# One phase for position products, prompt compression, gates and masks in a hybrid decoder step

## What was changed

The work of `weigh_positions`, `compress_prompt` and `prepare_attention` is in one phase, `compress_prompt`. TensorE turns the prompt rows out of the projected rows (`kv_a`), which are the weights of 64 products with a strided view of the identity; the reload from DRAM is gone. The position products go first for keys, then for values, and each step waits for the one before it. The two halves of the weights arrive in that order too. The masks are loaded and the gates made in this phase, and ScalarE and VectorE split the first four cache chunks at its end; the attention phase no longer does that. Stretches are left out at "...".

```diff
-        rows = m.v_hg[:].rearrange("p i f -> p (i f)")[:, 0:PAIRS * 2 * width].rearrange(
-            "p (s c k n) -> p s c k n", s=PAIRS, c=2, k=KVH)
+        rows = m.prompt_rows[:].rearrange("p (s c k n) -> p s c k n", s=PAIRS, c=2, k=KVH)
+        position = sb("position_products", [P, 2, HID])
...
+        product_bank = (m.bank[4], m.bank[5], m.bank[0], m.bank[1])
         @block.sync
         def _(sp):
+            sp.dma_start(m.pos[:], m.dram["cmp_pos"]).then_inc(pos_in, 16)
+            for c in range(2):
+                for l in range(2):
+                    sp.dma_start(m.w1[c][:, l], m.dram["cmp_w1"][:, c, l]).then_inc(w1_in[c], 16)
+            sp.dma_start(m.table[:], m.dram["page_table"]).then_inc(table_in, 16)
             sp.dma_start(m.dram["gated"], m.gate_b[:]).then_inc(gate_saved, 16)
+            for target, source in ((m.w2_k, "cmp_w2_k"), (m.w2_v, "cmp_w2_v")):
+                sp.dma_start(target[:], m.dram[source]).then_inc(w2_in, 16)
+            sp.wait_ge(table_in, 16)
+            sp.wait_ge(m.rows_stored, 8 * 16)
+            sp.wait_ge(turned, 4)
             for q in range(QUADS):
                 load_raw(sp, m, q)
+            for target, source in zip(m.masks, ("causal_add", "window_add", "near_add", "cmp_keep")):
+                sp.dma_start(target[:], m.dram[source]).then_inc(masks_in, 16)
+            sp.wait_ge(masks_in, 16 * len(m.masks))
             sp.wait_ge(gate_saved, 16)
         @block.tensor
         def _(pe):
-            for c in range(2):
-                for k in range(KVH):
-                    for s in range(PAIRS):
-                        last = nc.tensor.transpose(m.bank[2 * c + k][:, s * n_half:(s + 1) * n_half],
-                                                   m.row_halves[:, 2 * c + k, 2 * s:2 * s + 2].rearrange("n s d -> n (s d)"),
-                                                   m.identity[0:n_half, 0:n_half])
-                    last.then_inc(turned, 1)
-            pe.wait_ge(rows_kept, 4)
+            for a in range(2 * KVH):
+                out = m.bank[a][:].rearrange("p (s n) -> p s n", s=PAIRS)
+                for i in range(QT):
+                    for j in range(2):
+                        last = nc.tensor.matmul(out[j * HEAD:(j + 1) * HEAD, :, i * 8:(i + 1) * 8],
+                                                m.kv_a[:, i, a * HEAD:(a + 1) * HEAD],
+                                                m.identity[:].rearrange("t (n s j) -> t j s n", s=PAIRS, j=2)[:, j],
+                                                start=True, stop=True)
+                last.then_inc(turned, 1)
             for u in range(UNITS):
                 c, f = u // 2, u % 2
+                if not f:
+                    pe.wait_ge(rows_kept, 2 * (c + 1))
+                    pe.wait_ge(w1_in[c], 2 * 16)
                 for l in range(2):
                     for s in range(PAIRS):
-                        last = nc.tensor.matmul(m.bank[u][:, l * 256:l * 256 + width],
+                        last = nc.tensor.matmul(product_bank[u][:, l * 256:l * 256 + width],
...
+            for c in range(2):
+                pe.wait_ge(weighted, 2 * PAIRS * (c + 1))
+                for f in range(2):
+                    last = nc.tensor.matmul(m.bank[6 + c][:, f:f + 1], position[:, c, f * P:(f + 1) * P],
+                                            m.mean_weights[:, 0:1], start=True, stop=True)
+                last.then_inc(bias_done, 1)
+            pe.wait_ge(w2_in, 2 * 16)
...
+            def weigh_position(c):
+                dve.wait_ge(w1_in[c], 2 * 16)
+                for n in range(2 * PAIRS):
+                    l, s = n // PAIRS, n % PAIRS
+                    w1, pos = m.w1[c][:, l, s], m.pos[:, c, l, s:s + 1]
+                    if n == 0:
+                        last = nc.vector.tensor_scalar(position[:, c], w1, pos, None, ALU.mult)
+                    else:
+                        dve.wait_ge(weighted, 2 * PAIRS * c + n)
+                        last = nc.vector.scalar_tensor_tensor(out=position[:, c], in0=w1, scalar=pos,
+                                                              in1=position[:, c], op0=ALU.mult, op1=ALU.add)
+                    last.then_inc(weighted, 1)
+            def scale_bias(c):
+                dve.wait_ge(bias_done, c + 1)
+                nc.vector.tensor_scalar(m.hidden_bias[:, 2 * c:2 * c + 2], m.bank[6 + c][:, 0:2], float(DM), None,
+                                        ALU.mult).then_inc(bias_ready, 1)
+            def half_sum(u):
+                dve.wait_ge(high_kept, u + 1)
+                nc.vector.tensor_tensor(before[:, u % 2],
+                                        product_bank[u][:, 0:width].rearrange("p (k n) -> p k n", k=KVH),
+                                        high[:, :, 1:n_half + 1], ALU.add).then_inc(sum_ready, 1)
             nc.vector.memset(high[:], 0.0).then_inc(zeroed, 1)
             nc.vector.memset(m.kc_prompt[:], 0.0).then_inc(zeroed, 1)
             nc.vector.memset(m.vc_prompt[:], 0.0).then_inc(zeroed, 1)
-            for c in range(2):
-                for k in range(KVH):
-                    dve.wait_ge(turned, 2 * c + k + 1)
-                    nc.vector.tensor_copy(rows[:, :, c, k],
-                                          m.bank[2 * c + k][:].rearrange("p (s n) -> p s n", s=PAIRS)).then_inc(rows_kept, 1)
-            for u in range(UNITS):
-                dve.wait_ge(high_kept, u + 1)
-                nc.vector.tensor_tensor(before[:, u % 2], m.bank[u][:, 0:width].rearrange("p (k n) -> p k n", k=KVH),
-                                        high[:, :, 1:n_half + 1], ALU.add).then_inc(sum_ready, 1)
-            dve.wait_ge(product_done, UNITS)
-            for l in range(2):
+            for a in range(2 * KVH):
+                dve.wait_ge(turned, a + 1)
+                nc.vector.tensor_copy(rows[:, :, a // 2, a % 2],
+                                      m.bank[a][:].rearrange("p (s n) -> p s n", s=PAIRS)).then_inc(rows_kept, 1)
+            dve.wait_ge(pos_in, 16)
+            weigh_position(0)
+            weigh_position(1)
+            half_sum(0)
+            half_sum(1)
+            scale_bias(0)
+            for l in (1, 0):
                 dve.wait_ge(weights_high, l + 1)
                 nc.vector.tensor_tensor(m.w1_low[0][:, l], m.w1[0][:, l], m.w1_high[0][:, l].bitcast(F32), ALU.subtract)
+                if l:
+                    half_sum(2)
+                    half_sum(3)
+                    scale_bias(1)
+            dve.wait_ge(gate_saved, 16)
+            for i in range(QUADS):
+                dve.wait_ge(chunk_high, i + 1)
+                nc.vector.tensor_tensor(chunk_of(m.rows_low, i), m.raw[i], chunk_of(m.rows_high, i).bitcast(F32),
+                                        ALU.subtract)
         @block.scalar
         def _(act):
             act.wait_ge(zeroed, 3)
-            for c in range(2):
+            nc.scalar.activation(m.gates[:], m.kv_b[:, 0:QT, 256:280], ACT.Sigmoid)
+            def weight_high(c):
+                act.wait_ge(w1_in[c], 2 * 16)
                 for l in range(2):
                     nc.scalar.activation(m.w1_high[c][:, l], m.w1[c][:, l], ACT.Copy).then_inc(weights_high, 1)
-            for u in range(UNITS):
+            def keep_high(u):
                 act.wait_ge(product_done, u + 1)
-                part = m.bank[u][:, 256:256 + width].rearrange("p (k n) -> p k n", k=KVH)
+                if u:
+                    act.wait_ge(sum_ready, u)
+                part = product_bank[u][:, 256:256 + width].rearrange("p (k n) -> p k n", k=KVH)
                 nc.scalar.activation(high[:, :, 0:n_half], part, ACT.Copy).then_inc(high_kept, 1)
+            def silu(u):
                 act.wait_ge(sum_ready, u + 1)
+                act.wait_ge(bias_ready, u // 2 + 1)
                 nc.scalar.activation(hidden[:, u // 2, u % 2], before[:, u % 2], ACT.Silu,
                                      bias=m.hidden_bias[:, u:u + 1]).then_inc(hidden_ready, 1)
+            weight_high(0)
+            weight_high(1)
+            keep_high(0)
+            keep_high(1)
+            silu(0)
+            silu(1)
+            keep_high(2)
+            keep_high(3)
+            for q in range(QUADS):
+                act.wait_ge(m.page_in[q], 16 * CHUNK)
+                nc.scalar.activation(chunk_of(m.rows_high, q), m.raw[q], ACT.Copy).then_inc(chunk_high, 1)
+            silu(2)
+            silu(3)
             act.wait_ge(blocks_done, 1)
...
-def prepare_attention(nc, m):
...
@@ -1317,7 +1391,8 @@
         @block.sync
         def _(sp):
             for i in range(QUADS, QUADS * STEPS):
-                sp.wait_ge(chunk_split, i - QUADS + 1)
+                if i >= 2 * QUADS:
+                    sp.wait_ge(chunk_split, i - 2 * QUADS + 1)
                 load_raw(sp, m, i)
                 if i == QUADS * 2:
                     sp.wait_ge(zeroed, 2)
@@ -1379,7 +1454,8 @@
```

(85 more changed lines are left out.)

## The program it belongs to

```python
def compress_kv(kv, pos, w1, w2):
    halves = kv[:, :n_half * 16].reshape(B, n_half, 16, 2, N_KV_HEADS, HEAD_DIM)
    h_lo = einsum('bnschd,csdf->bnchf', halves + posh[0][:, :, None, :], w1h[:, 0])
    h_hi = einsum('bnschd,csdf->bnchf', halves + posh[1][:, :, None, :], w1h[:, 1])
    hid = silu(h_lo[:, :-1] + h_hi[:, 1:])
    return einsum('bnchf,cfd->bnchd', hid, w2)

proj = rms_norm(h, norm_mix) @ w_in
gate_a = sigmoid(gate_a)                      # one for each branch and head
kv_blocks = compress_kv(kvc_all, cmp_pos, cmp_w1, cmp_w2)
o_cmp, p_cmp = compressed_attention(q_a, kv_blocks, qpos)
o_nsa = gate_a[:, :, 0] * o_cmp + gate_a[:, :, 1] * o_slc + gate_a[:, :, 2] * o_win
```

## Baseline

| | |
|---|---|
| median of 3 runs | 2195.67 us (2191.34 to 2197.66) |
| the profiled execution: time, span | 2192.83 us, 2191.0 us |
| PE busy | 1981.4 us (90%) |
| DVE busy | 986.8 us (45%) |
| ACT busy | 684.6 us (31%) |
| mean granted TensorE clock | 0.96 |
| 520 to 540 us: PE busy, DMA | 0.00 us; 333 and 225 GB/s in its two halves |
| 570 to 580 us: PE busy, granted clock | 2.08 us, 0.50 |

### Its profile

How to read it: one execution, slowest core, us unless ns; L and a number is a source line. 1 busy time by engine, 2 the same in 40 slices (tenths; PEclk the granted TensorE clock), 3 DMA queues, 4 the chain that set the end, 5 groups by cost and what they waited for, 6 DMA issues and landing times. The chain is left out here.

```text
span 2191.0 us, 36693 instructions
## 1 busy us (share of the span) xinstructions
PE 1981.4 (90%) x13849; PEld 1807.9 (83%) x13849; DVE 986.8 (45%) x2156; ACT 684.6 (31%) x1466; POOL 50.4 (2%) x89
## 2 busy tenths in 40 slices
PE   3997999895799999998878999999999999999885
PEld 3985878774678888885558999999999999999885
DVE  6213753334455555555645443332333223336545
ACT  4211511311445445454523333310112101214442
POOL 2000000000000000000000000000000000000000
PEclk9998999997899999999978999999999999999998
DMA  3110012325211112203353111111111111111112
GB/s 120 38 39 20 0 49 67 96 90 158 73 47 43 40 54 84 59 20 85 103 192 117 38 48 48 48 39 48 48 47 44 43 48 48 38 39 41 55 45 80
DMA packets 117239, 133.70 MB, mean 61 GB/s; under 512 B 16297, under 2 KB 97218, under 8 KB 116042
## 3 DMA queue, kind: packets, MB, share of 16 engines
q1 hardware_dynamic: 107722, 124.42, 18.1%
q10 hardware_dynamic: 9408, 7.88, 1.1%
HBM read 120.91 MB, written 15.53 MB: 62 GB/s over the span
## 5 line engine op out<-in xcount | busy, mean ns | idle before, releaser
L326 PE MATMUL banks<-normed_high,dense_high 128*128 128x344 f32 x1248 | 400.6, 321 | 13.9 <-DVE ple_result L2394 11.2
L327 PE MATMUL banks<-normed_low,dense_high 128*128 128x344 f32 x1248 | 398.6, 319 | 0.0
L328 PE MATMUL banks<-normed_high,dense_low 128*128 128x344 f32 x1248 | 398.6, 319 | 0.0
L308 ACT ACTIVATE dense_high<-dense_raw 128x1024 fp32r<-128x1024 f32 (+2 forms) x91 | 89.2, 981 | 524.2 <-PE banks L328 493.7
L326 PEld LDWEIGHTS banks<-normed_high,dense_high 128*128 128x128 f32 x1248 | 234.5, 188 | 16.9 <-DVE ple_result L2394 13.2
L326 PE MATMUL banks<-xn_high,dense_high 128*128 128x344 f32 x720 | 233.4, 324 | 11.5 <-DVEq L312 11.5
L327 PEld LDWEIGHTS banks<-normed_low,dense_high 128*128 128x128 f32 x1248 | 234.4, 188 | 0.2
L328 PEld LDWEIGHTS banks<-normed_high,dense_low 128*128 128x128 f32 x1248 | 234.6, 188 | 0.0
L327 PE MATMUL banks<-xn_low,dense_high 128*128 128x344 f32 x720 | 232.1, 322 | 0.0
L328 PE MATMUL banks<-xn_high,dense_low 128*128 128x344 f32 x720 | 232.0, 322 | 0.0
L1353 PE MATMUL banks<-cache_high,compress_w_high 128*128 128x256 f32 x512 | 152.6, 298 | 12.6 <-DVE cache_low L1606 12.6
(11 more groups left out here) (365 smaller groups left out, 3557.5 us busy)
## 6 DMA issues: line engine op xcount, KB each, us to landing
dense_raw<-in_w_gate_up SPq DMA_DIRECT2D x44, 512.0 KB, 3.8
kv_a<-in_cache_cmp SPq DMA_DIRECT2D x256, 64.0 KB, 1.8
key_slot<-in_slc_k SPq DMA_DIRECT2D x128, 64.0 KB, 1.9
dense_raw<-in_w_down SPq DMA_DIRECT2D x16, 512.0 KB, 3.5
value_slot<-in_slc_v SPq DMA_DIRECT2D x80, 64.0 KB, 1.8
x_chunk<-in_x SPq DMA_DIRECT2D x8, 516.0 KB, 3.7
h<-in_x SPq DMA_DIRECT2D x1, 4128.0 KB, 13.7
out_y<-result SPq DMA_DIRECT2D x8, 516.0 KB, 3.0
```

The costliest lines, as they stand in the source:

```text
L308: self.nc.scalar.activation(self.high[:, s, 0:n], self.raw[:, s, 0:n], ACT.Copy).then_inc(self.high_ready[s], 1)
L326: self.nc.tensor.matmul(out, self.high[:, s, k], high[:, k, cols(g)], start=k == 0, stop=False)
L327: self.nc.tensor.matmul(out, self.high[:, s, k], low[:, k, cols(g)], start=False, stop=False)
L328: last = self.nc.tensor.matmul(out, self.low[:, s, k], high[:, k, cols(g)], start=False, stop=k == n - 1)
```

## Timing with the edit

Run time went down by 1.1%.

The changed kernel takes 2169.92 us (median of 4 runs, 2168.75 to 2171.9); beside it the kernel before took 2194.19 us (4 runs, 2191.34 to 2197.66). The ratio is 0.989, with a 95% interval of 0.9877 to 0.9904: 24.3 us or 1.1% faster, where 2174 us had been forecast. The profiled spans are 2167.0 and 2191.0 us.

What follows compares the result with a forecast made beforehand. The stretch before the first cache product was taken as bound by VectorE's chain; that product moves from 577.9 to 555.5, 22 us saved, giving 2174 us, between 2169 and 2181.

Steps and rivals of the forecast that it cites:

- the prompt products: TensorE in the merged phase: 128 products, 16.2 us, run beside VectorE's position steps from 528 to 545.
- the reload of the prompt rows: Between last projection and first cache product: the reload from DRAM was listed as removed from the path, with no separate size.
- The turning: TensorE, ahead of the weights' arrival at about 528.1: 64 small products take about 7.3 us, as 32 turnings took 3.6.
- The strongest case for the other side: Strided reads make each of 64 turning products take 0.6 us instead of 0.11; time about 2205 us; slower given 0.02.
- VectorE's chain: VectorE in the merged phase: the longest chain, 32 position steps each waiting for the one before, 16.5 us, to 544.6.
- The tail: After the position steps end at 544.6: sums, bias, activation, weight remainders and cache splits; cache product starts at about 555.5.
- the one for sums, bias and activation: Directly after the position steps: sums, bias and sigmoid-weighted activation take about 2 us, an estimate.
- The other pieces: Rest of the tail: two weight remainders of 2.3 us, two sums between them (1.2 us), four cache splits (about 2.5 us).
- The first splits: First four cache splits, 574.7 to 577.9, leave the attention phase's path; four splits in the tail cost about 2.5 us.

## Afterwards

### Why the prediction was right in its time, though some of its steps missed

**The main cause.** The gain of 24.3 us is waiting time between the last projection and the first cache product. Counted from the first load issued there, this stretch shrank in the profiled executions from 58.2 to 34.7 us, 23.5 us less, while what follows it took 1613.1 and 1613.0 us. The largest part is that TensorE's prompt products now run while VectorE makes the position products. With the products held back until the position steps were done, the stretch was 16.9 us longer, 51.6 us, and the kernel took 2186.4 us. The second part is the phase for masks and gates: put back, it made the stretch 6.2 us longer and the kernel took 2175.7 us. These two are 23.1 us together. That this is near the whole is in part cancelling, as the lines of the kernel before show (start us, busy us):

```profile
528.59 11.96 DVE L2169 SCALAR_TENSOR_TENSOR position_products<-compress_w,pos,position_products 128x256 f32<-128x256 f32 x30
...
547.39 16.17 PE L1127 MATMUL banks<-v_hg,compress_w 128*128 128x128 f32 x128 [0.78 <-DVE v_hg L1151]
...
564.13 4.48 DVE L1160 TENSOR_TENSOR compress_w_low<-compress_w,compress_w_high 128x2048 fp32r<-128x2048 f32 x2
```

Off the path are the prompt products (16.2 us), the bias and the turning between the position steps and the products (540.5 to 547.4, 6.8 us), and the phase for masks and gates (568.6 to 574.7, 6.1 us): 29.1 us. Against them the weights came 0.9 us later in the phase, the position steps took 16.2 us where two overlapped chains had taken 12.5, and the remaining tail was 0.9 us longer: 5.6 us. That leaves the 23.5.

**The reload was not on the path, yet had to go.** The prediction named the reload of the prompt rows among the things taken off the path. This step was mis-stated. The new turning and the merged phase were tried one at a time:

| stretch up to the first cache product, us | rows reloaded | rows turned from the projected ones |
|---|---|---|
| separate phases | 58.2 | 60.0 |
| merged phase | 50.4 | 34.7 |

Alone, the new turning costs 1.8 us, and the kernel took 2198.0 us against 2195.5. In the merged phase it is worth 15.8 us, and with the reload kept there the kernel took 2185.5 us. Before, the reload's traffic ended near 540 us, while VectorE was still on its position steps until 540.5, so it was hidden. Once the other work no longer stands behind the position phase, the reload is what everything waits for: kept, it gave the rows only at 539.1 us, and the turned rows are needed by the products and, by program order, come ahead of VectorE's steps too. The 15.8 us hold for a reload issued behind the weights. Issued ahead of them, its 1 MB at the 158 GB/s below would hold the weights back by about 6.6 us, an estimate; this was not tried. The reload was slow for its size. It moved 158 GB/s between 534 and 539 us, when the large weight loads ahead of it had 413 GB/s. Its packets are of 256 bytes, and the page's count of packets under 512 B fell from 16,297 to 12,137 without it. By the Trainium skill, "DMA: Bandwidth & Descriptors", section "Specifications", a transfer should have at least 512 bytes to run at full rate; the two rates agree with it. They don't single out the packet size, though: the reload also fills 64 partitions where the weights fill 128, and no run separates the two.

**The turning.** It was forecast at 7.3 us and to fit ahead of the weights. It took 7.4 us, from 519.4 to 526.8, and the weights released both engines at 528.6. The 7.3 us doubled the time of 32 turnings of another form (a transpose of reloaded rows, 0.114 us each) for 64 products of projected rows; the prediction gave no reason for the same price, and that it fitted was in part luck. The strongest case for the other side, 0.6 us for each product with the strided operand, did not occur: it was 0.12 us.

**VectorE's chain.** 32 steps that each wait for the one before were forecast at 16.5 us, to end at 544.6. They took 16.2 us, from 528.6 to 544.9. But the sentence that VectorE is the longest chain was wrong for the kernel as measured: it is one of two of equal length. Without all 32 steps the stretch was 34.3 us, 0.3 less than 34.7, because TensorE's products took 16.2 us from the same weights, and the bias stands behind them. The number was not harmed, as both ends agree. This tie is not built in. TensorE had waited 1.83 us for the weights, and the granted clock of the 4 us from 529 on is 0.64. With the first four splits put back in the attention phase the weights happened to come earlier, TensorE waited 0.94 us, the granted clock is 1.00, and the products were done at 543.5, one us ahead of VectorE's last step at 544.5. The same 4 us in the changed kernel and in that one (us, then busy time and count of PE, PEld, DVE, ACT and POOL, granted clock, DMA share, GB/s):

```profile
529.00:533.00 4.00, 4.00 (x25) 4.00 (x25) 3.74 (x8) 3.25 (x2) 0.00 (x0) 0.64 1.02 308
```

```profile
529.00:533.00 4.00, 4.00 (x38) 4.00 (x38) 3.71 (x9) 2.89 (x2) 0.00 (x0) 1.00 0.99 285
```

In that trace VectorE was the longest chain, as the prediction had it. (The prediction called the prompt products 128; they are 64, each with two records in the trace.)

**The tail.** From the end of the position steps to the first cache product 10.9 us were forecast, and 9.2 measured. Here lies what the forecast missed of the stretch, 35.8 us against 34.7: the tail was 1.7 us shorter and the position steps 0.3 us, while the weights came 0.9 us later in the phase. The term that was mis-sized is the one for sums, bias and activation, 2 us on VectorE's path. VectorE doesn't wait for the activation, which ScalarE makes beside the weight remainder, and that term took 1.0 us (544.77 to 545.74). The other pieces came near their forecasts: two remainders of 2.28 us, 1.0 us between them, four splits of 2.5 us in all.

**The time.** 2169.9 us lies 4.1 us under the forecast of 2174 and 0.9 us above the lower end of its range. Of the 4.1 us, 1.5 are that the kernel before took 2194.2 us beside the changed one and not 2195.7. What follows the stretch, untouched by the changes in it, took between 1609.8 and 1618.1 us in the eight traces, so that the range held owes something to luck.

**The first splits.** The prediction took them off the path with 3.2 us and priced them again in the tail with 2.5, so it expected little from moving them. With the four splits back in the attention phase the stretch was 34.5 us against 34.7, and counted from the first position step it was 0.9 us longer, so moving them gave no gain that one trace can show.

### What to carry to other kernels

Price a merge of phases by the longest chain of each engine within the new phase, not by the phases that disappear: here two chains of 16 us run side by side, and everything else is tail. A load that is hidden today can be the first thing that a merged phase waits for, so ask of each input what it would be hidden behind afterwards; two changes that give +1.8 and -7.8 us alone can give -23.5 together. When two chains end together, shortening one of them, even to nothing, gives almost nothing: here 0.3 us for 16 us of work.

### What the runs showed of the hardware

**TensorE's clock paid back a part of longer turning.** With the new turning in the old phases the turning took 3.7 us more, but the stretch grew by 1.8 only. The two lines are of the same 5 us, first in that kernel, then in the kernel before (us, then busy time and count of PE, PEld, DVE, ACT and POOL, granted clock, DMA share, GB/s):

```profile
545.00:550.00 5.00, 4.41 (x80) 4.17 (x77) 1.94 (x3) 4.95 (x3) 0.00 (x0) 0.83 0.53 216
```

```profile
545.00:550.00 5.00, 4.22 (x28) 4.03 (x27) 2.02 (x3) 5.00 (x4) 0.00 (x0) 0.50 0.98 354
```

In the first kernel TensorE had turned rows without a pause since 542.1 us, and the granted clock of these 5 us is 0.83, partly the full 2.4 GHz. In the kernel before it had turned rows from 543.0 to 546.6 and then waited 0.8 us, and the clock is 0.50, the lower level, 1.2 GHz. The products behind then took 14.56 us instead of 16.17. By the Trainium skill, "TensorE: Matmul & The Clock Gate", section "What's actually happening", the array goes from 1.2 to 2.4 GHz once it has been kept busy; the two lines agree.

**The turning ran at one pace on either clock.** The changed kernel, same columns, and VectorE's copies of the four quarters of the turned rows:

```profile
519.00:523.00 4.00, 3.58 (x64) 3.61 (x66) 1.14 (x4) 1.76 (x4) 0.00 (x0) 0.50 0.56 168
523.00:527.00 4.00, 3.82 (x70) 3.58 (x66) 1.52 (x3) 0.00 (x0) 0.00 (x0) 0.97 1.01 420
```

```profile
521.51 0.69 DVE L1214 COPY prompt_rows<-banks 128x512 f32<-128x512 f32 x1 [1.58 <-PE banks L1147]
523.32 0.69 DVE L1214 COPY prompt_rows<-banks 128x512 f32<-128x512 f32 x1 [1.12 <-PE banks L1147]
525.10 0.69 DVE L1214 COPY prompt_rows<-banks 128x512 f32<-128x512 f32 x1 [1.09 <-PE banks L1147]
526.86 0.69 DVE L1214 COPY prompt_rows<-banks 128x512 f32<-128x512 f32 x1 [1.07 <-PE banks L1147]
```

At a granted clock of 0.50 TensorE ran 64 records in 3.58 busy us, at 0.97 it ran 70 in 3.82, and the quarters follow each other by 1.81, 1.78 and 1.76 us. The prompt products, by contrast, follow the clock: in 4 us TensorE ran 19 of their records at 0.50, with the products held back until the position steps were done, and 38 at 1.00, with the first splits put back. What holds the turning's pace at the higher clock was not tried; the weight loads, busy for nearly as long (3.61 and 3.58 us), are one candidate. The Trainium skill, "SBUF — State Buffer", section "Door 1: The DMA port swizzle", says that each access that crosses to a new line of 16 bytes pays a penalty, and the identity is read here with 64 bytes between neighbours. No run here shows a price for it: at the higher clock 64 records of prompt products, which read 128 neighbouring columns each, took 7.38 us, 0.90 ns for each column of a record, and the turning, 128 records of 64 columns in 7.40 us, took 0.90 ns too. Whether it is what keeps the turning from going faster there stays open.
